# Output projection between the last attention rounds, finer staging of the weights in the first phase, and the final norm in the next chunk's gate/value steps

### What is the reference?

```
mod = silu(c) @ ada_w + ada_b;  sh1, sc1, g1, sh2, sc2, g2 = split(mod, 6)      # per sequence
h = rms_norm(x, norm1_g) * (1 + sc1) + sh1
q, k, v, gb, gc, xs = split(h @ w_in + b_in)        # 8 query heads, 2 key heads, 64 wide; conv group 512 wide
y_attn = sliding_window_attention(rope(q), rope(k), v, sinks)                   # window 128
y_conv = gc * causal_dwconv3(gb * xs, conv_w)
y = concat(rms_norm(y_attn, out_norm_attn_g), rms_norm(y_conv, out_norm_conv_g))
x = x + g1 * (y @ w_o)
h = rms_norm(x, norm2_g) * (1 + sc2) + sh2
gate, val = split(h @ w_up)                         # 2816 wide each
f = silu(causal_dwconv3(gate, ffn_conv_w, ffn_conv_b)) * val
x = x + g2 * (f @ w_down)
out = rms_norm(x, final_norm_g)
```

### What does the change do?

Five things change. The float32 weights come in pieces of 512 KB in place of 1 MB, with 11 staging buffers (4 before) up to the gate/value weights, 7 (2 before) for those and 4 (2 before) for the down weights; each half has its caster, the staging also uses the down ring, and the bfloat16 gate/value copies are stored by halves. The modulation weights and the down weights are laid out on the host so that a partition's part of a piece is contiguous, and 12 small constants come in two transfers. The first modulation pieces are placed among the first norm's steps. The output projection starts at attention round 12, uses two PSUM banks in place of four, and each of its token tiles waits for its own transposed attention tile. The product of two scale factors moves from GpSimd into VectorE's scaling of the attention output, the final norm of a chunk moves from the `dn` steps to the `up` steps of the next, and the load of the next input rows is put at the `t2` steps.

```diff
 NWI = 3
 NWU = 3
 NWD = 3
+NPACK = 1 + 32 + 8 + 8 + 17 + 12 + 8 + 3 * NJ + NJ
 DB = [(0, 4), (4, 8), (8, 12), (12, 16), (16, 20), (20, 22)]
 NB = len(DB)
 ATT = 17
+WO_FROM = 12
 A_KIND = ["q", "q", "q", "q", "k"] + ["xs", "gb", "gc"] * 4
...
@@ -58,28 +61,44 @@
     for t in range(23):
         yield ("win", t), 2.2
     for t in range(ATT):
-        yield ("att", t), 2.1 if t < 8 else 1.0
-    for t in range(11):
+        yield ("att", t), 2.1 if t < 8 else 1.5 if t < WO_FROM else 0.6
+        if t >= WO_FROM:
+            yield ("wo", t - WO_FROM), 2.0
+    for t in range(ATT - WO_FROM, 11):
         yield ("wo", t), 2.2
-        if t in (3, 5):
-            yield ("tab", t // 2 - 1), 0.0
+        if t in (5, 7):
+            yield ("tab", (t - 5) // 2), 0.0
     for t in range(5):
         yield ("t2", t), 1.8
 
 
 
-PIECES = ([("ada", v, k) for v in (0, 1) for k in range(4)] + [("in", p, 0) for p in range(9)]
+BLOCKS = ([("ada", v, k) for v in (0, 1) for k in range(4)] + [("in", p, 0) for p in range(9)]
           + [("ada", 2, k) for k in range(4)] + [("wo", k, 0) for k in range(4)]
           + [("ada", v, k) for v in (3, 4, 5) for k in range(4)] + [("up", j, 0) for j in range(NJ)]
           + [("dn", w, 0) for w in range(2 * NB)])
-FIRST = {name: [p[0] for p in PIECES].index(name) for name in ("in", "wo", "up", "dn")}
-CASTER = ["ac" if kind == "up" and i % 3 != 2 or kind == "ada" and k % 2 == 0 else "dv" for kind, i, k in PIECES]
-STAGE = [p % 4 if p < FIRST["up"] else (p + 1) % 2 if FIRST["up"] % 2 else p % 2 for p in range(len(PIECES))]
+FIRST = {name: [b[0] for b in BLOCKS].index(name) for name in ("in", "wo", "up", "dn")}
+
+
+def halves(block):
+
+    kind, i, k = BLOCKS[block]
+    return [(kind, i, k, h) for h in range(1 if kind == "dn" and i % NB == NB - 1 else 2)]
+
+
+PIECES = [p for b in range(len(BLOCKS)) for p in halves(b)]
+AT = {p: n for n, p in enumerate(PIECES)}
+CASTER = ["ac" if kind in ("ada", "in", "up") and h == 0 else "dv" for kind, i, k, h in PIECES]
+UP0, DN0 = AT["up", 0, 0, 0], AT["dn", 0, 0, 0]
+UP_SLOTS = [8, 9, 10, 0, 1, 2, 3]
+STAGE = [p % 11 if p < UP0 else UP_SLOTS[(p - UP0 + UP0 % 11 - 8) % 7] if p < DN0 else (p - DN0) % 4
+         for p in range(len(PIECES))]
...
 def piece_places():
 
-    at = {("n1", 5): list(range(8)), ("t1", 4): [8, 9]}
+    at = {("tab", 1): [0, 1], ("tab", 2): [2], ("n1", 0): [3], ("n1", 1): [4], ("n1", 2): [5], ("n1", 3): [6],
+          ("n1", 4): [7], ("t1", 4): [8, 9]}
     for p in range(1, 8):
         at["win", 2 * p] = [8 + p + 1]
     for k in range(4):
@@ -93,20 +112,20 @@
         at["wo", 4 + 2 * k] = [FIRST["up"] + k]
     for j in range(3, NJ):
         at["up", j - 2] = [FIRST["up"] + j]
-    at["up", 21] = [FIRST["dn"]]
-    at["up", 22] = [FIRST["dn"] + 1]
-    for w in range(2, 2 * NB):
-        at["dn", 4 * (w - 2) + 3] = [FIRST["dn"] + w]
-    return at
+    for w in range(NWD):
+        at["up", NJ - 1 + w] = [FIRST["dn"] + w]
+    for w in range(NWD, 2 * NB):
+        at["dn", 4 * (w - NWD) + 3] = [FIRST["dn"] + w]
+    return {step: [AT[p] for b in blocks for p in halves(b)] for step, blocks in at.items()}
 
 
 def ffn_rounds(c):
     for t in range(NJ + 2):
         yield ("up", t), 4.3
+        if c > 0 and t % 2 == 0 and 4 <= t < 20:
+            yield ("fin", (t - 4) // 2), 0.0
     for u in range(8 * NB + 2):
         yield ("dn", u), 1.05
-        if c > 0 and u % 2 == 1 and 15 <= u < 31:
-            yield ("fin", (u - 15) // 2), 0.0
 
 
 FFN_COST = sum(cost for _, cost in ffn_rounds(1))
@@ -149,8 +168,8 @@
         if c == 0:
             for p in places.get((kind, t), ()):
                 full.append(("pc", 0, p))
-                if p in (7, 32):
-                    full.append(("mod", 0, p // 32))
+                if PIECES[p] in (("ada", 1, 3, 1), ("ada", 4, 3, 1)):
+                    full.append(("mod", 0, PIECES[p][1] // 4))
     return full
 
...
-        ca_rep = wdn[2][:].rearrange("p j n -> p (j n)")[:, 0:1024].rearrange("p (k m) -> p k m", k=8)
...
+        ca_rep = a1b[1][:].bitcast(BF16).rearrange("p (k m) -> p k m", k=8)
...
-        stg = ([xin[:, 8 + 2 * i:10 + 2 * i, :].rearrange("p a b -> p (a b)") for i in range(2)]
-                 + [fT32[:, 1024 + 2048 * i:3072 + 2048 * i] for i in range(2)])
+        stg = ([xin[:, 8 + i, :] for i in range(4)] + [fT32[:, 1024 + 1024 * i:2048 + 1024 * i] for i in range(4)]
+               + [w[:].rearrange("p j n -> p (j n)").bitcast(F32) for w in wdn])
         gfin_b = sb("gfin_b", [128, D])
...
-        SMALL = 16
+        SMALL = 4
...
+        def cast_wait(q, block):
+
+            for piece in halves(block):
+                p = AT[piece]
+                q.wait_ge(cast_done[CASTER[p]], cast_count(p))
+
         def staged(q, p):
 
             q.wait_ge(d_st[STAGE[p]], 16 * STAGE[:p + 1].count(STAGE[p]))
-            kind, i, _ = PIECES[p]
+            kind, i, k, h = PIECES[p]
             if kind == "ada":
-                q.wait_ge(pe_ada, ada_at(p) - 2)
+                q.wait_ge(pe_ada, ada_at(i, k) - 2)
             elif kind == "in":
                 q.wait_ge(pe_win, 2 * (i - NWI) + 2)
                 q.wait_ge(d_si[i % NWI], 16 * (i // NWI))
             elif kind == "up":
                 q.wait_ge(pe_ada, 24)
-                q.wait_ge(pe_val, i - 2)
-                q.wait_ge(d_su[i % NWU], 16 * (i // NWU))
+                q.wait_ge((pe_gate, pe_val)[h], i - 2)
+                q.wait_ge(d_su[i % NWU][h], 16 * (i // NWU))
             elif kind == "dn" and i < NWD:
-                q.wait_ge(pe_ada, 24)
+                last = [x for x in range(UP0, DN0) if STAGE[x] == 8 + i][-1]
+                q.wait_ge(cast_done[CASTER[last]], cast_count(last))
             elif kind == "dn":
                 run0, b0 = divmod(i - NWD, NB)
                 q.wait_ge(*((pe_down, 4 * run0 + 4) if b0 == NB - 1 else (pe_row, (NB - 1) * run0 + b0 + 1)))
                 q.wait_ge(d_sd[i % NWD], 16 * (i // NWD))
 
-        def ada_at(p):
-            return [x[0] for x in PIECES[:p]].count("ada")
-
-        def ada_sb(p):
-            return wsu_flat[ada_at(p) % 3].rearrange("p (k n) -> p k n", k=8)
...
@@ -434,7 +451,7 @@
                 for stage, u in skewed(8, 10)[t]:
                     if stage == 9 and u % 2 == 1:
                         uses.append(("yt", u // 2))
-                    elif stage == 0 and (c, u) != (0, 0):
+                    elif stage == 0 and u != 1 and (c, u) != (0, 0):
                         uses.extend(("sc", 2 * u + kg) for kg in range(2))
             return uses
 
@@ -442,6 +459,8 @@
 
         def att_bank(c, use):
 
+            if use[0] == "sc" and use[1] // 2 == 1:
+                return ((4, (dv_v, 4 * c + 4)), (7, (dv_rcv, c + 1)))[use[1] % 2]
             uses = ATT_USES[min(c, 1)]
...
@@ -590,12 +611,13 @@
                         continue
                     i = t
                     tt, h = divmod(i, 2)
-                    bank = WO_BANK[i % 4]
+                    bank = WO_BANK[i % 2]
                     if c == 0:
-                        q.wait_ge(cast_done["dv"], cast_count(FIRST["wo"] + 3))
-                    q.wait_ge(ac_yev, 4 * c + 4)
-                    if i >= 4:
-                        q.wait_ge(dv_x1, 8 * c + i - 3)
+                        cast_wait(q, FIRST["wo"] + 3)
+                    q.wait_ge(ac_yev, 4 * c + tt + 1)
+                    q.wait_ge(dv_ya, 8 * c + 8)
+                    if i >= 2:
+                        q.wait_ge(dv_x1, 8 * c + i - 1)
                     for kc in range(8):
                         yk = yTa[:, kc, :] if kc < 4 else yTc[:, kc - 4, :]
...
-                            dst = (wsu_flat[ada_at(t) % 3] if what == "ada" else wsu_flat[i % NWU] if what == "up"
-                                   else wsi[i % NWI][:].rearrange("p k n -> p (k n)"))
-                            e.tensor_copy(out=dst, in_=src).then_inc(cast_done["dv"], 1)
+                            e.tensor_copy(out=cast_dst(t), in_=src).then_inc(cast_done["dv"], 1)
                         elif what == "wo":
                             q.wait_ge(dv_gb, 2)
-                            for f in range(2):
-                                ins = e.scalar_tensor_tensor(out=Wo_sb[:, 2 * i + f, :], in0=src[:, f * D:(f + 1) * D],
-                                                             scalar=gout[:, 2 * i + f:2 * i + f + 1], in1=g_b[0],
-                                                             op0=ALU.mult, op1=ALU.mult)
-                            ins.then_inc(cast_done["dv"], 1)
+                            e.scalar_tensor_tensor(out=Wo_sb[:, 2 * i + h, :], in0=src,
+                                                   scalar=gout[:, 2 * i + h:2 * i + h + 1], in1=g_b[0],
+                                                   op0=ALU.mult, op1=ALU.mult).then_inc(cast_done["dv"], 1)
                         else:
                             q.wait_ge(dv_gb, 4)
```

(160 more changed lines are left out.)

72 lines of the change are left out of this document (24 added, 48 removed).

### Where does the old version spend its time?

How to read it: one execution, slowest core, us unless ns; L and a number is a source line. 1 busy time by engine, 2 the same in 40 slices (tenths; PEclk the granted TensorE clock), 3 DMA queues, 4 the chain that set the end, 5 groups by cost and what they waited for, 6 DMA issues and landing times.

```text
span 3020.1 us, 50358 instructions; the slowest of 8 cores (3014.3 to 3020.1 us)
## 1 busy us (share of the span) xinstructions
PE 2787.3 (92%) x15366; PEld 1323.4 (44%) x15366; DVE 1804.0 (60%) x3849; ACT 1356.5 (45%) x2206; POOL 392.0 (13%) x788
## 2 busy tenths in 40 slices
PE   2558889999999999999999999999999999999997
PEld 1233334444444444444444444444444444444443
DVE  2545765656566665657566565756566575656653
ACT  3245434454535445444544544453544545344432
POOL 0011130201102020110202011020201102020101
PEclk9769999999999999999999999999999999999999
DMA  8978975544545545464554536454554545455344
GB/s 253 292 220 263 291 209 149 147 153 123 185 143 164 152 149 158 122 184 137 161 154 149 158 120 185 136 162 153 151 160 127 178 133 175 148 153 154 116 145 142
DMA packets 269686, 502.32 MB, mean 166 GB/s; under 512 B 21424, under 2 KB 130992, under 8 KB 268272
## 3 DMA queue, kind: packets, MB, share of 16 engines
q1 hardware_dynamic: 245456, 412.32, 46.4%
q0 software_dynamic: 23968, 86.78, 8.2%
HBM read 443.45 MB, written 55.57 MB: 165 GB/s over the span
## 4 chain that ended last, share of the span: by engine, by line
PE 75%; DMA 8%; issue 5%; ACT 4%; DVE 4%; POOL 2%; SPq 1%; DVEq 0%; ACTq 0%; POOLq 0%
PE ps L619 19%; PE ps L632 17%; PE ps L652 15%; PE ps L529 14%; PE ps L601 5%; DMA out<-sb_xin 2%; DMA sb_fT<-ada_w 2%; DMA sb_xin<-w_up_l 2%; PE ps L506 2%; PE ps L562 1%; PE ps L577 1%; DVE sb_a1b L1007 1%; PE ps L539 1%; ACT sb_a1b L772 1%; ACT sb_junk L667 1%
## 5 line engine op out<-in xcount | busy, mean ns | idle before, releaser
L619 PE MATMUL ps<-sb_hTf,sb_wsu 128*128 128x512 bf16 x2816 | 668.7, 382 | 22.9 <-DVE sb_a1b L1007 12.9
L652 PE MATMUL ps<-sb_wdn,sb_fT 128*128 128x512 bf16 x2816 | 674.5, 381 | 0.3 <-DVE sb_xin L1032 0.3
L632 PE MATMUL ps<-sb_hTf,sb_wsu 128*128 128x512 bf16 x2816 | 664.0, 380 | 0.0
L997 DVE SCALAR_TENSOR_TENSOR sb_a1b<-ps,sb_fcw,sb_a1b 128x511 f32<-128x511 f32 x352 | 263.0, 747 | 445.0 <-ACT sb_a1b L772 445.0
L529 PE MATMUL ps<-sb_hTm,sb_wsi 128*128 128x512 bf16 x2176 | 502.0, 380 | 7.5 <-ACT sb_hTm L708 3.3
L632 PEld LDWEIGHTS ps<-sb_hTf,sb_wsu 128*128 128x128 bf16 x2816 | 276.1, 98 | 334.2 <-issue 3.5
L619 PEld LDWEIGHTS ps<-sb_hTf,sb_wsu 128*128 128x128 bf16 x2816 | 272.1, 98 | 341.1 <-issue 34.0
L652 PEld LDWEIGHTS ps<-sb_wdn,sb_fT 128*128 128x128 bf16 x2816 | 259.9, 98 | 302.7 <-issue 32.5
L772 ACT ACTIVATE sb_a1b<-ps,sb_fcb,sb_fcw 128x512 f32<-128x512 f32 x352 | 270.8, 769 | 182.4 <-PE ps L619 182.0
L667 ACT ACTIVATE sb_junk<-sb_xin 128x1024 bf16<-128x1024 f32 x192 | 202.4, 1054 | 309.2 <-DVE sb_xin L981 268.5
L529 PEld LDWEIGHTS ps<-sb_hTm,sb_wsi 128*128 128x128 bf16 x2176 | 212.9, 98 | 266.7 <-issue 12.2
(11 more groups left out here) (119 smaller groups left out, 2591.9 us busy)
## 6 DMA issues: line engine op xcount, KB each, us to landing
sb_wsu<-wup_bf SPq DMA_DIRECT2D x660, 256.0 KB, 2.9
sb_wdn<-wdn_bf SPq DMA_DIRECT2D x150, 512.0 KB, 4.0
sb_wsi<-ws_bf SPq DMA_DIRECT2D x135, 512.0 KB, 3.7
out<-sb_xin POOLq DMA_DIRECT2D x64, 512.0 KB, 5.3
sb_xin<-x POOLq DMA_DIRECT2D x52, 512.0 KB, 6.3
sb_xin<-w_up_l SPq DMA_DIRECT2D x22, 1024.0 KB, 9.6
sb_xin<-ada_w SPq DMA_DIRECT2D x12, 1024.0 KB, 11.9
sb_fT<-ada_w SPq DMA_DIRECT2D x12, 1024.0 KB, 14.1
```

Source lines behind the costliest of these rows:

```text
L619: ins = e.matmul(ps[t % 2][:, :], lhsT=wsu[n % NWU][:, 0, kc, :], rhs=hTf[:, kc, :], start=kc == 0, stop=kc == 7)
L632: ins = e.matmul(ps[2 + j % 2][:, :], lhsT=wsu[n % NWU][:, 1, kc, :], rhs=hTf[:, kc, :], start=kc == 0, stop=kc == 7)
L652: ins = e.matmul(ps[tt][:, :], lhsT=fT[:, j, tt * 128:(tt + 1) * 128], rhs=wdn[w % NWD][:, j - DB[b][0], :], start=j == 0, stop=j == NJ - 1)
L997: e.scalar_tensor_tensor(out=a[:, 1:T], in0=gate[:, 0:T - 1], scalar=fw[:, j, 1:2], in1=a[:, 1:T], op0=ALU.mult, op1=ALU.add).then_inc(dv_ ...
```

### How fast was the old version?

| what | value |
|---|---|
| time, median of 3 (lowest to highest) | 3019.92 us (3016.84 to 3026.41) |
| the profiled execution: its own time, and its span on the slowest core | 3021.59 us, 3020.1 us |
| TensorE matmul busy in the span | 2787.3 us (92%) |
| VectorE, ScalarE, GpSimd busy | 1804.0, 1356.5, 392.0 us |
| moved by the transfers | 502.32 MB, mean 166 GB/s |

### Faster or slower?

Faster: a run takes 2.8% less time than it did.

The change makes the kernel faster: 2935.85 us (median of 4) against 3019.3 us (median of 4), a ratio of 0.9717 with a 95% interval of 0.9695 to 0.9739, or 83.5 us less.

What follows compares the result with a forecast made beforehand. It took TensorE as the limit from the second chunk on and weight transfers as the limit in the first 450 us. 3020 - 30 (first phase) - 14 (steady state) = 2976 us, range 2935 to 3008 us, 8 times in 10.

Steps and rivals of the forecast that it cites:

- the sum: Whole kernel: 3020 us less 30 us and 14 us, giving 2976 us.
- the prediction's term for the steady state: Later chunks: TensorE waits 21.8 us for scaled attention output, 8.4 us for second norm's rows; about half, 14 us, returns.
- The two banks left for the projection: Output projection in the later chunks: having only two PSUM banks gives some of the 14 us away; no separate size.
- The first phase: First 450 us, weight loading and casting: three slices short by 43 us of transfer time; about two thirds, 30 us, return.
- Longer contiguous rows: Weight layout in memory, read by the loads: claimed to gain zero.
- The product on GpSimd: Attention output scaling: one GpSimd step leaves the chain, a reason for part of the 14 us; not sized alone.
- The other side: Final norm in steps where VectorE frees gate banks: at most 90 us over 15 chunks, about 3066 us; given little weight.

### Why was the prediction right in direction and too small?

The prediction was 2976 us, 44 us less than before, with 2935 to 3008 us as its range. Measured were 2935.85 us, 83.5 us less, in a ratio of 0.9717 (0.9695 to 0.9739), and that ratio makes 2934.5 us of 3019.9: the value lies at the very end of the range, on it by one count and just outside by the other, and the sum is about half of the gain.

**Main cause.** The steady state gave 47.2 us over the 13 full chunks 2 to 14 (2274.9 to 2227.7 us on core 7). With the four schedule parts put back (order of the projection, banks of the scores, product on GpSimd, place of the final norm and the input loads) and the new first phase kept, 41.7 of these were lost again. Two parts carry them. With only the projection put back behind the attention rounds the 13 chunks took 19.0 us more, and with only the second pair of scores put back into the two shared PSUM banks 16.4 us more (medians of the eight cores: 48.3, 44.0, 20.6 and 14.5 us).

**The step that failed** is the prediction's term for the steady state: "about half, 14 us, should come back" of 30.2 us of waits. It was mis-sized in three ways.

- It left a wait out. Score matmuls waited 13.3 us over the 13 chunks for ScalarE's exponentials, the first of which stands behind a 1.28 us table load (that the load makes it late is read from the timeline; the banks were tested). The waits of TensorE had that row, 14.3 us on core 4 from 450 to 2900 us, and the diff had the few lines that give the second pair of scores banks of their own. The prediction spoke of neither, and they are worth 16.4 us.
- It halved the rest. Projection matmuls between two transposes leave 6.5 us for a chain of 2.75 us where there was one group of 1.03 us, so the wait for the scaled attention output did not shrink by half, it vanished (20.2 to 0 us). The wait for the second norm's rows vanished too (8.0 to 0 us). With the four parts put back 3.0 us of it returned, and none of it when the final norm alone stayed in its new place and the other three were put back: in the old order those 3.0 us hang on the norm's old place. What took away the other 5.0 us no run isolated. The two banks left for the projection, which were to give some away, cost TensorE nothing in the 13 chunks, where no projection matmul waits for VectorE; over the whole span such waits are 2.6 us.
- It took the idle time for the cost. The two rows below are the view by windows of chunks 2 to 14, before and changed. Idle time of TensorE fell by 39.8 us (2274.9 - 2227.95 before, 2227.7 - 2220.51 after), but the chunks became 47.2 us shorter. The other 7.4 us are busy time with the same 12,235 matmuls. The profile shows four matmuls before a wait as 1.03 us, while four in a stream take 0.86 us; there were 75 waits before and 27 after, and 48 x 0.17 = 8 us. The ends of matmuls are modelled in the profile, their starts are not, and by the starts too a row of eight takes 1.73 us in a stream. "TensorE: Matmul & The Clock Gate" of the Trainium skill, under "Step-by-step: what each phase is for", says that in a stream the drain of one matmul overlaps the fill of the next. The 0.17 us agree with a wait exposing that drain. They are no price for each wait, though: against the changed kernel's 2220.5 us, TensorE's busy time was 4.3 us more with the order alone put back (39 waits for 27), 1.4 us more with the banks alone (56 waits) and 3.6 us less with the final norm alone (26 waits).

```profile
611.10:2886.00 2274.90, 2227.95 (x12235) 1055.34 (x12234) 1403.30 (x3087) 1057.28 (x1766) 285.93 (x606) 1.00 0.50 151
```

```profile
572.90:2800.60 2227.70, 2220.51 (x12235) 1055.79 (x12234) 1402.10 (x3087) 1050.98 (x1766) 263.77 (x554) 1.00 0.50 154
```

**The first phase** was priced at 30 us, from slices short of transfers by 43 us, two thirds of it counted. With the four schedule parts put back it gave 38.1 us. The mechanism fits: the slices from 0, 160 and 200 us now move 256, 266 and 299 GB/s, by which, counted against 313 GB/s as the 43 us were, 28 of them are back, and the first gate matmul starts 26.3 us sooner. The 313 GB/s taken for full queues were not their most, since the slice from 120 us now moves 334. Finer pieces, more buffers, the casters and the layouts changed together, and no run tells them apart. That 30 comes close to 38.1 is in part luck, as two things were not in it. Chunk 0 itself gained nothing on core 7 (205.3 us both times; 4.0 us in the median of the eight cores): its gate/value steps got 8.3 us shorter (129.0 to 120.7; the gate matmuls' waits for VectorE fell from 10.0 to 1.9 us) and its down steps as much longer (76.3 to 84.6), in which TensorE's waits, 17.7 us together against 13.3 before, are for VectorE's steps of the mixer and none for weights. And chunk 1 gained 9.8 us with the first phase alone. Before, the last staged weights were followed by one burst of transfers, four input tiles among them, and TensorE stood for 6.82 us from 433 us for gate weights behind it (core 4, the row is below; 6.21 us on core 7), and the eight matmuls after it took 3.50 us where eight before it took 1.89, at a granted clock of 0.86 over 428 to 440 us; now an input tile is loaded as soon as each staging buffer is free, and no such wait is in the trace. That the burst is the cause is read from the two traces, not isolated by a run. The timeline of TensorE in the kernel before:

```profile
431.47 1.89 PE L632 MATMUL ps<-sb_hTf,sb_wsu 128*128 128x512 bf16 x8
440.18 3.50 PE L619 MATMUL ps<-sb_hTf,sb_wsu 128*128 128x512 bf16 x8 [6.82 <-DMA sb_wsu<-wup_bf]
```

Longer contiguous rows were priced at zero. With the old schedule and the new first phase the 13 chunks took 5.5 us less than before, which is theirs and that of all else that was not put back; it was not isolated.

**The product on GpSimd** was named as a reason for half of the gain. Put back alone it changed nothing (2225.6 us against 2227.7 for 13 chunks, 2930.87 us against 2935.85). In the old order it and any interplay of the parts are worth 4.0 us together.

**The other side**, the final norm in the steps in which VectorE frees the gate banks, was called unlikely and priced at 90 us if all of it reached TensorE. With it put back alone the 13 chunks took 4.4 us less (3.2 us in the median of the eight cores). So the effect has the sign that was named and about a twentieth of the size (90 us over 15 chunks would be 78 over 13). It does come through the gate bank: once a chunk the gate matmuls start 0.2 us late, 2.7 us over 13 chunks. But it is not VectorE's row tile that is in the way: VectorE, idle for 3.25 us, waits for ScalarE, which has the final norm's 1.05 us square in front of the gate's activation.

**The sum with measured terms**, on one core: 38.1 us from the new first phase, 41.7 us from the schedule in the 13 chunks, and 7.0 us from the schedule elsewhere (4.8 in chunk 0, 2.1 in chunk 1, 0.6 in the last, less 0.5 before them) are the 86.8 us between its spans of 3019.5 and 2932.7 us.

### What carries over to other kernels?

Read the waits of the bounding engine by place, and for each ask how much independent work the new order puts between its two ends: if that is longer than the chain, count the whole wait, and expect the gain in time to come out somewhat above the idle time. List every wait in the steady stretch and look for each in the diff, also in the few lines that only pick a PSUM bank. Once a chain was covered here, shortening it was worth nothing, and moving other work away from it even cost a little; such parts are to be timed alone.

### What was not expected of the hardware?

Waits of TensorE cost more here than their idle time in the profile. With 27 waits in place of 75 in 13 chunks, 39.8 us of idle time and 7.4 us of busy time went with the same matmuls, 0.15 us (7.4 / 48) for each wait in the mean of this pair; single runs with one part put back give other means, so it is no constant. A table load of ScalarE, 1.28 us in each chunk, stood ahead of the exponentials that held two score banks, and TensorE waited 0.69 us for the bank there; with two more banks this wait is gone. And a 1.05 us square that moved among ScalarE's gate activations made TensorE's gate matmuls 0.2 us late by way of VectorE, in a gap too short to show among the waits: it is seen only in the distance between starts, 1.93 us for 1.73.
